# Order of high-weight and low-weight products inside a projection block

**Trace summary.** How to read it: one execution, slowest core, us unless ns; L and a number is a source line. 1 busy time by engine, 2 the same in 40 slices (tenths; PEclk the granted TensorE clock), 3 DMA queues, 4 the chain that set the end, 5 groups by cost and what they waited for, 6 DMA issues and landing times.

```text
span 1256.4 us, 25340 instructions
## 1 busy us (share of the span) xinstructions
PE 1239.4 (99%) x8630; PEld 1125.5 (90%) x8630; DVE 882.7 (70%) x1550; ACT 768.8 (61%) x1487; POOL 455.2 (36%) x413
## 2 busy tenths in 40 slices
PE   8999999999999999999999899999999999999998
PEld 8988888888988988888889699999999889888887
DVE  5687877876576677778779885555447776877654
ACT  6566777765555587776566864444446776655433
POOL 2011477731000167761144037760001330688100
PEclk9999999999999999999999999999999999999999
DMA  7642566667665456567555055555556443665665
GB/s 263 188 138 77 183 197 186 185 216 212 214 184 160 136 185 192 187 187 227 176 168 154 34 156 181 173 183 180 172 165 195 153 133 110 184 193 184 208 191 154
DMA packets 65904, 218.65 MB, mean 174 GB/s; under 512 B 9168, under 2 KB 13472, under 8 KB 65696
## 3 DMA queue, kind: packets, MB, share of 16 engines
q1 hardware_dynamic: 63488, 210.99, 54.6%
q10 hardware_dynamic: 2336, 6.58, 1.6%
HBM read 214.04 MB, written 1.08 MB: 171 GB/s over the span
## 4 chain that ended last, share of the span: by engine, by line
PE 73%; DVE 8%; issue 7%; POOL 6%; ACT 3%; DMA 1%; POOLq 0%; SPq 0%; ACTq 0%; DVEq 0%
PE bank L377 19%; PE bank L361 12%; PE bank L363 11%; PE bank L362 11%; PE bank L378 10%; POOL scratch L660 3%; DVE wlo L345 3%; DVE uhi_ulo L443 1%; POOL ahi_alo L664 1%; POOL scratch L662 1%; PE bank L1034 1%; PE bank L1019 1%; PE bank L1312 1%; DVE scratch L652 1%; ACT ahi_alo L611 1%
## 5 line engine op out<-in xcount | busy, mean ns | idle before, releaser
L345 DVE TENSOR_TENSOR wlo<-raw,whi 128x1024 fp32r<-128x1024 f32 x390 | 502.8, 1301 | 156.3 <-ACT whi L340 154.9
L340 ACT ACTIVATE whi<-raw 128x1024 fp32r<-128x1024 f32 x390 | 406.6, 1047 | 176.6 <-PE bank L378 92.8
L377 PE MATMUL bank<-uhi_ulo,whi 128*128 128x512 f32 x960 | 336.5, 394 | 0.7 <-DVE uhi_ulo L443 0.6
L378 PE MATMUL bank<-uhi_ulo,wlo 128*128 128x256 f32 x960 | 269.2, 280 | 0.0
L361 PE MATMUL bank<-uhi_ulo,whi 128*128 128x272 f32 (+1 forms) x808 | 238.0, 295 | 2.3 <-DVE wlo L345 2.2
L363 PE MATMUL bank<-uhi_ulo,wlo 128*128 128x272 f32 (+1 forms) x808 | 231.2, 286 | 0.0
L362 PE MATMUL bank<-uhi_ulo,whi 128*128 128x272 f32 (+1 forms) x808 | 230.3, 285 | 0.0
L377 PEld LDWEIGHTS bank<-uhi_ulo,whi 128*128 128x128 f32 x960 | 180.2, 188 | 42.5 <-DVE uhi_ulo L443 1.7
L377 PE MATMUL bank<-ahi_alo,whi 128*128 128x512 f32 x608 | 212.4, 393 | 0.0
L378 PEld LDWEIGHTS bank<-uhi_ulo,wlo 128*128 128x128 f32 x960 | 180.4, 188 | 0.1
L378 PE MATMUL bank<-ahi_alo,wlo 128*128 128x256 f32 x608 | 170.5, 280 | 0.0
(11 more groups left out here) (321 smaller groups left out, 1847.8 us busy)
## 6 DMA issues: line engine op xcount, KB each, us to landing
raw<-stream SPq DMA_DIRECT2D x390, 512.0 KB, 4.0
scratch<-decay ACTq DMA_DIRECT2D x8, 416.0 KB, 3.8
scratch<-relh ACTq DMA_DIRECT2D x8, 384.0 KB, 3.5
scratch<-scratch SPq DMA_DIRECT2D x60, 34.0 KB, 2.6
constants<-consts SPq DMA_DIRECT2D x1, 1300.0 KB, 10.6
h<-xT SPq DMA_DIRECT2D x4, 256.0 KB, 4.6
out<-h SPq DMA_DIRECT2D x8, 128.0 KB, 4.0
raw<-stream SPq DMA_DIRECT2D x2, 256.0 KB, 4.8
```

The costliest lines, as they stand in the source:

```text
L340: act.activation(whi[:, s, 0:w], raw[:, s, 0:w], ACT.Copy).then_inc(w_hi, 1)
L345: dve.tensor_tensor(wlo[:, s, 0:w], raw[:, s, 0:w], whi[:, s, 0:w].bitcast(F32), ALU.subtract).then_inc(w_lo, 1)
L377: pe.matmul(dst, hi, both[:, :, c0 + i, FIRST], start=first and i == 0, stop=end, skip_group_check=True)
L378: mm = pe.matmul(dst[:, 0:SEQ], lo, both[:, 0, c0 + i, FIRST], start=False, stop=end, skip_group_check=True)
```

**Old kernel.**

| | before |
|---|---|
| time, median of 3 (us) | 1258.68 |
| profiled execution, its own time (us) | 1258.15 |
| span of its profile (us) | 1256.4 |
| TensorE matmul busy (us, share) | 1239.4, 99% |
| VectorE busy | 882.7, 70% |
| ScalarE busy | 768.8, 61% |
| GpSimd busy | 455.2, 36% |
| granted TensorE clock, mean | 0.999 |

**Task.**

```python
def swiglu(u, w_gate, w_up, w_down):
    return (jax.nn.silu(u @ w_gate) * (u @ w_up)) @ w_down
...
        u = rms_norm(h, g_mix[layer])
        h = h + mixer(u, ...)              # u @ w_in, attention, o @ w_out
        u = rms_norm(h, g_ffn[layer])
        h = h + swiglu(u, w_gate[layer], w_up[layer], w_down[layer])
...
def sq_relu_mlp(x, w1, w2):
    h = jax.nn.relu(x @ w1)
    return (h * h) @ w2
```

**Modification.** In both functions the chunk loop becomes two loops: the first does all products of the high weights and waits only for `w_hi`, the second does the eight (or fewer) products of the low weights and waits for `w_lo` ahead of it. `chunks_mm`, which does parts of some output blocks, keeps the old order.

```diff
         def unit_mm(pe, n, dst, xhi, xlo, cols, chunks=DC, at=0, first=True, last=True, x=None, used=True, inside=None):
             s = n.mod(RING)
-            pe.wait_ge(w_lo, (n + 1).value())
+            pe.wait_ge(w_hi, (n + 1).value())
             for i in range(chunks):
                 if inside is not None and i == 5:
                     inside()
                 if x is not None:
                     ready, count = x(i)
                     pe.wait_ge(ready, count)
-                hi, lo = (w[:, s, (at + i) * P:(at + i + 1) * P] for w in (whi, wlo))
-                a, b = xhi[:, i, cols], xlo[:, i, cols]
-                pe.matmul(dst, hi, a, start=first and i == 0, stop=False)
-                pe.matmul(dst, hi, b, start=False, stop=False)
-                mm = pe.matmul(dst, lo, a, start=False, stop=last and i == chunks - 1)
+                hi = whi[:, s, (at + i) * P:(at + i + 1) * P]
+                pe.matmul(dst, hi, xhi[:, i, cols], start=first and i == 0, stop=False)
+                pe.matmul(dst, hi, xlo[:, i, cols], start=False, stop=False)
+            pe.wait_ge(w_lo, (n + 1).value())
+            for i in range(chunks):
+                lo = wlo[:, s, (at + i) * P:(at + i + 1) * P]
+                mm = pe.matmul(dst, lo, xhi[:, i, cols], start=False, stop=last and i == chunks - 1)
...
         def wide_mm(pe, n, dst, both, c0, chunks, first, last, x):
             s = n.mod(RING)
-            pe.wait_ge(w_lo, (n + 1).value())
+            pe.wait_ge(w_hi, (n + 1).value())
             for i in range(chunks):
                 if x is not None:
                     ready, count = x(c0 + i)
                     pe.wait_ge(ready, count)
-                hi, lo = (w[:, s, i * P:(i + 1) * P] for w in (whi, wlo))
-                end = last and i == chunks - 1
-                pe.matmul(dst, hi, both[:, :, c0 + i, FIRST], start=first and i == 0, stop=end, skip_group_check=True)
-                mm = pe.matmul(dst[:, 0:SEQ], lo, both[:, 0, c0 + i, FIRST], start=False, stop=end, skip_group_check=True)
+                pe.matmul(dst, whi[:, s, i * P:(i + 1) * P], both[:, :, c0 + i, FIRST], start=first and i == 0,
+                          stop=last and i == chunks - 1, skip_group_check=True)
+            pe.wait_ge(w_lo, (n + 1).value())
+            for i in range(chunks):
+                mm = pe.matmul(dst[:, 0:SEQ], wlo[:, s, i * P:(i + 1) * P], both[:, 0, c0 + i, FIRST], start=False,
+                               stop=last and i == chunks - 1, skip_group_check=True)
```

**Forecast.** The prediction took TensorE as the bound where the change acts. It summed 1258.7 - 2.4 (early waits won back) + 3 (late low products) = 1259.3 us, and predicted 1259.2 us, 8 times in 10 between 1255.5 and 1263.5 us.

**Outcome.** Change in run time: +0.26%.

| | before | after |
|---|---|---|
| median of 9 runs each (us) | 1258.16 | 1261.24 |
| lowest to highest (us) | 1257.62 to 1260.28 | 1260.53 to 1262.91 |
| span of the profile (us) | 1256.4 | 1259.0 |
| waits of TensorE for the low split, narrow blocks (us) | 2.6 | none |
| waits of wide blocks for normalised chunks (us) | 0.6 | 2.9 |

The ratio is 1.0026, with a 95% interval from 1.0017 to 1.0036: the change costs some 3 us. In the words of the forecast this is the case "slower" by over 0.2%, which had a chance of 0.25, though the interval reaches down to 0.17%. In the kernel after, L360 and L361 are the high products of `unit_mm` and L365 the low ones; L377 and L381 are those of `wide_mm`; L447 writes the low part of the normalised activations.

The account below looks back on a forecast made before the run.

Parts of the forecast that it names:

- slower: Whole kernel: time rises by over 0.2%, chance 0.25.
- a change within 0.2%: Whole kernel: time stays within 0.2% of the kernel before, chance 0.54.
- The same column rate whatever the order: Wide and narrow blocks: 768 columns take 0.348 and 0.35 us, so regrouping was expected to change nothing.
- Low products behind the last chunk: Blocks awaiting activations: seven more products of 0.117 us after the last chunk; 2.5 us in three wide blocks, narrower maybe 1.
- The early start: Kernel start and one output block: high products start before the low split, winning back 2 to 2.7 us of waits.
- The 0.4 us that were to come back at an output block: One output block: part of the 2 to 2.7 us of low-split waits expected back.
- The extra wait in the middle of each block draining TensorE's queue: Some 390 blocks: a fifth of 0.1 us each, 8 us, giving 1267 us; no chance of its own.

**Why the prediction was right in its range and wrong in its reason.**

The main cause of the measured 3 us: the wide blocks lost 4.2 us, 2.4 us of it in the pace of equal blocks and 1.8 us in the three that follow a norm, and only about 1.4 us came back at the start of the kernel. With the old order put back in the wide blocks alone, the kernel took 1257.31 us instead of 1261.24, below the 1258.45 us that the kernel before took beside it. The forecast of 1259.2 us held because its range, 1255.5 to 1263.5 us, was wider than the whole effect, so the hit is owed to that width and not to the working: the largest chance, 0.54, was for a change within 0.2%, and the pace, the largest term of the loss, was not in the sum.

- **"The same column rate whatever the order": wrong, and the largest term.** The forecast gave the regrouping nothing, because wide and narrow blocks of 768 columns a chunk ran at 0.348 and 0.35 us. That comparison was too coarse: 0.5% of a block decided here, and read over whole blocks the two differ already in the kernel before, 2.793 us for a wide and 2.840 us for a narrow block of 256 columns. By the change a wide block (eight chunks, 16 matmuls, from start to start) went from 2.793 to 2.807 us; over the three stretches of gate, up and down blocks that is 2.4 us. A narrow block of 272 columns went from 3.027 to 3.013 us, one of 256 columns stayed at 2.840 us.
- **What the pace hangs on.** It isn't the wait in the middle of the block: with that wait taken away and the order kept, a block stayed at 2.807 us. It isn't a charge for neighbours of the same width: with two high products, then two low ones, four times, a block took 2.760 us and the kernel 1253.92 us, faster than either order. Both the order and the place of the operands count: with the order of the change and the activation chunks 320 columns apart instead of 272, a gate or up block took 2.757 us, and a down block, whose chunks were left alone, 2.807 us. Why they count stays open: a new order also changes which weights are loaded behind one another, no run tells that from the order of the activations, and the old order was not run with the wider spacing.
- **Low products behind the last chunk: right in mechanism, too large.** The forecast took seven low products, 0.8 us, for each of three wide blocks, 2.5 us. The three lost 0.56 to 0.63 us each, 1.77 us: before the change the last chunk's pair was followed by a short gap that the low products now fill in part (from the last chunk to the next other matmul it was 0.59 us, and is 1.28 us). With the old order in just these three blocks the kernel took 1259.71 us, 1.5 us less than with the change. One narrow block after a norm, at 745 us, lost 0.5 us as well.
- **The early start: right in mechanism, too large.** 2.4 us were to come back, 1.4 us did. The kernel's second block began 1.73 us earlier, at 11.43 instead of 13.16 us, but then TensorE met another wait, in the timeline of the kernel after:

```profile
21.07 0.70 PE L477 MATMUL bank<-sum_of_squares,ones 128*128 128x256 f32 x2 [0.84 <-POOL sum_of_squares L460]
```

The sums of GpSimd had moved less (the first began at 12.07 instead of 12.54 us), so a part of the lead was spent waiting for them; the wait for the low split that fell away at 28.68 us (0.65 us before) gave some of it back. The 0.4 us that were to come back at an output block, where TensorE had waited for the low split at 123.69 us, didn't: TensorE began that block early, at 121.76 us, and then stood still ahead of the next one, for a PSUM bank that VectorE had not yet read:

```profile
125.32 0.39 PE L360 MATMUL bank<-ahi_alo,whi 128*128 128x256 f32 x1 [0.55 <-DVE h L570]
```

- **The extra wait in the middle of each block draining TensorE's queue, named as the way to 1267 us: didn't happen.** With and without that wait a wide block took 2.807 us. The kernel became slower all the same, by a way that the forecast did not name.

The forecast of 1259.2 us was 2.0 us below the median. Its sum took 3 us for the late low products, where its own terms, 2.5 and 1 us, give 3.5. With the right sizes its terms for the start and for the late low products come to -1.4 + 1.8 + 0.5, some 0.9 us. Missing were the 2.4 us that the wide blocks lost in pace and, the other way, 0.8 us that the 272-column blocks won between 746 and 935 us. Together that is 2.5 us of the 2.67 us by which the last matmul started later.

**What to carry to other kernels.**

Where one engine is busy for the whole span, an order of instructions with the same work isn't free: read the start-to-start distance over many equal blocks, to a nanosecond, and try two or three orders and spacings of the operands, since here these moved a block by 50 ns of 2800. Splitting a wait in two (start on what is ready, wait for the rest later) paid here at the start of the kernel, 1.4 us, and lost where the second half came to stand behind another late input, some 0.6 us a block: in blocks that wait for freshly made activations, finish each chunk as it comes. What an engine gains at the front it may lose again in waiting for the next producer: after the early start TensorE waited 0.84 us for the sums of GpSimd, and with the faster blocks of the wider spacing 1.6 us for the hidden activations.

**What the runs showed of the hardware.**

The same 16 matmuls of a block, at a granted clock of 1.00 and with no wait between them, took 2.757 (a mean of 2.77 and 2.74 in turn), 2.760, 2.780, 2.793 or 2.807 us, depending on the order of the products and on the spacing of the activation chunks. These paces repeat from kernel to kernel: the kernel before and the one with only its narrow blocks changed have the same 2.793 us, and three kernels with all high products first and the old spacing have the same 2.807 us.

The Trainium skill (TensorE: Matmul & The Clock Gate, section "Wait — 56ns, not 53.3ns?") gives a warm matmul N / 2.4 GHz and a fixed cost of about 2.5 ns behind it. An estimate from that page is 8 x 768 / 2.4 + 16 x 2.5 = 2600 ns for a block, with no term for the order. The traces don't agree: the fastest blocks took 2757 ns, and the cost above the columns was not the same for all orders, so the measurement decides.

A semaphore wait in the middle of a block that was met in time cost nothing measurable: a wide block took 2.807 us with it and without it.
